# Second layer's experts in blocks of four groups of 32 rows, eight experts a turn

### What is the reference?

```python
def moe_ffn(t, router_w, router_b, w_gate, w_up, w_down, sh_gate, sh_up, sh_down):
    ...
    shared = (jax.nn.silu(t @ sh_gate) * (t @ sh_up)) @ sh_down
    def body(acc, blk):
        e, tok, w = blk
        xb = t[tok]
        hid = jax.nn.silu(xb @ w_gate[e]) * (xb @ w_up[e])
        yb = (hid @ w_down[e]) * w[:, None].astype(t.dtype)
        return acc.at[tok].add(yb), None
    out, _ = lax.scan(body, shared, (block_exp, slot_tok.reshape(n_blocks, MOE_BLOCK), slot_w.reshape(n_blocks, MOE_BLOCK)))
    return out
```

### Which lines change?

The plan of the second layer has blocks of four groups of 32 rows. Its lead-in has 4 blocks for eight experts, a turn has 3 blocks for eight experts, and there are 7 turns after the lead-in. Parts 4 to 7 of a turn use the same four places as parts 0 to 3. `load_behind` reloads places in the order in which the blocks free them, also within a turn and across turns. In both layers the first three experts are loaded from within `route`, as soon as the list of experts is there; the clearing of `x` and the constant part of `spot` are done on ScalarE in `route`, the parts of the weights on VectorE in `route`. With two tiles of tokens, the shared expert's first product is split around the routing's products.

```diff
-PLANS = (Plan([(0, 0), (0, 0), (1, 1), (1, 1), (2, 3)], [(0, 0), (1, 1), (2, 3)], 2),
-         Plan([(0, 0), (1, 1), (2, 3)], [(0, 1), (2, 3)], 1))
+PLANS = (Plan([(0, 0), (0, 0), (1, 1), (1, 1), (2, 3)], [(0, 0), (1, 1), (2, 3)], (SEQ + CTX) * TOPK),
+         Plan([(0, 0, 0, 1), (2, 2, 2, 3), (4, 4, 4, 5), (6, 6, 6, 7)], [(0, 0, 1, 2), (3, 3, 4, 5), (6, 6, 7, 7)], SEQ * TOPK))
...
+        self.groups = len(turn[0])
+        self.group_rows = P // self.groups
+        self.experts = max(max(b) for b in turn) + 1
+        self.cycles = self.experts // UNROLL
+        self.turns = NE // self.experts
...
+                @block.sync
+                def _(sp):
+                    sp.wait_ge(s_list, 1)
+                    for q in range(UNROLL - 1):
+                        self.load_expert(sp, layer, plan.listed_groups + q, q)
...
+                    zeros = self.k("ident")[:, 0:P].rearrange("p (a q) -> p a q", a=1).broadcast_to((P, D // P, P))
+                    for j in range(len(plan.turn)):
+                        act.activation(self.x[:, j, :].rearrange("p (c q) -> p c q", q=P), zeros, ACT.Copy, scale=0.0)
+                        act.activation(self.spot[:, j, 0:NT, 0:3], self.k("spot").rearrange("p (t w) -> p t w", w=3), ACT.Copy)
...
-                    for q in range(UNROLL):
-                        e = expert(None, q)
-                        if q == UNROLL - 1:
-                            sp.wait_ge(s_sd, n)
-                        gate_up(e, q)
-                        down(e, q)
-                        if q == 0:
-                            sp.wait_ge(s_x[0], 16)
+                    e = expert(None, UNROLL - 1)
+                    sp.wait_ge(s_sd, n)
+                    gate_up(e, UNROLL - 1)
+                    down(e, UNROLL - 1)
...
+                        def follow(place):
+                            used = [p for p in range(E) if last[p] == place and not (ends and p + UNROLL >= E)]
+                            return [(p % UNROLL, expert(before, p + UNROLL) if p + UNROLL < E else expert(turn, p + UNROLL - E)) for p in used]
...
-                            if of.quarters[0] == of.quarters[1]:
-                                mm = pe.matmul(ps[:, GUB, :], xT[:, of.j, c, :], gu[of.quarters[0]][:, c, :, :], start=(c == 0), stop=(c == KC - 1))
+                            if len(set(of.parts)) == 1:
+                                mm = pe.matmul(ps[:, GUB, :], xT[:, of.j, c, :], gu[of.parts[0] % UNROLL][:, c, :, :], start=(c == 0), stop=(c == KC - 1))
                             else:
-                                for h, q in enumerate(of.quarters):
-                                    mm = pe.matmul(ps[halves[h], GUB, :], xT[:, of.j, c, halves[h]], gu[q][:, c, :, :], start=(c == 0), stop=(c == KC - 1))
+                                for g, p in enumerate(of.parts):
+                                    mm = pe.matmul(ps[groups[g], GUB, :], xT[:, of.j, c, groups[g]], gu[p % UNROLL][:, c, :, :], start=(c == 0), stop=(c == KC - 1))
```

More of the change, by code:

```diff
@@ L62, with __init__ @@
 class Plan:
[L68 to L72, removed]
+    def __init__(self, first, turn, rows):
+        self.first, self.turn = first, turn
+        self.groups = len(turn[0])
[3 more added lines that the diff above has]
+        self.turns = NE // self.experts
+        self.more = -(-rows // 64 // len(turn)) + 1
@@ L73, in __init__ @@
         all_turns = [first] + [turn] * (self.turns - 1 + self.more + 1)
+        self.main = P * (len(first) + len(turn) * (self.turns - 1))
         self.place, self.room = np.zeros(NE), np.zeros(NE)
-        rank_h, over_h, rank_l, over_l = [], [], [], []
-        self.main = len(first) * 2 + len(turn) * 2 * (self.turns - 1)
+        rank_g, over_g, rank_l, over_l = [], [], [], []
+        size = [[sum(b.count(p) for b in blocks) for p in range(self.experts)] for blocks in (first, turn)]
+        big = [p for p in range(self.experts) if size[0][p] > max(size[1])]
@@ L77, in __init__ @@
+        small = [p for p in range(self.experts) if p not in big]
+        order = sorted(range(self.experts), key=lambda p: -size[1][p])
         for i, blocks in enumerate(all_turns):
-            halves = [q for b in blocks for q in b]
-            at = len(rank_h)
+            groups = [p for b in blocks for p in b]
+            at = len(rank_g)
             if i < self.turns:
-                ranks = [0, 1, NE - 2, NE - 1] if i == 0 else [2 + (self.turns - 1) * q + i - 1 for q in range(UNROLL)]
-                for q in range(UNROLL):
[L83 to L86, removed]
+                if i == 0:
+                    ranks = [big.index(p) if p in big else NE - len(small) + small.index(p) for p in range(self.experts)]
+                else:
+                    ranks = [len(big) + (self.turns - 1) * order.index(p) + i - 1 for p in range(self.experts)]
+                for p in range(self.experts):
+                    self.place[ranks[p]] = self.group_rows * (at + groups.index(p)) + 1
+                    self.room[ranks[p]] = self.group_rows * groups.count(p)
+                rank_g += [ranks[p] for p in groups]
+                over_g += [-1] * len(groups)
@@ L87, in __init__ @@
                 rank_l += ranks
-                over_l += [-1] * UNROLL
+                over_l += [-1] * self.experts
             else:
[L90 to L95, removed]
@@ L96, in __init__ @@
-        self.rank, self.over = np.array(rank_h + rank_l), np.array(over_h + over_l)
+                entry = [(i - self.turns) * len(turn) + b for b in range(len(turn))]
+                rank_g += [-1] * len(groups)
+                over_g += [entry[b] if g * self.group_rows < 64 else -1 for b in range(len(turn)) for g in range(self.groups)]
+                rank_l += [-1] * self.experts
+                over_l += [max([entry[b] for b in range(len(turn)) if turn[b][0] == p], default=-1) for p in range(self.experts)]
@@ L99 @@
+        self.listed_groups, self.loads = len(rank_g), len(rank_l)
+        self.rank, self.over = np.array(rank_g + rank_l), np.array(over_g + over_l)
 CONST = {}
[L100 to L101 removed]
+PLANS = (Plan([(0, 0), (0, 0), (1, 1), (1, 1), (2, 3)], [(0, 0), (1, 1), (2, 3)], (SEQ + CTX) * TOPK),
+         Plan([(0, 0, 0, 1), (2, 2, 2, 3), (4, 4, 4, 5), (6, 6, 6, 7)], [(0, 0, 1, 2), (3, 3, 4, 5), (6, 6, 7, 7)], SEQ * TOPK))
@@ L132, in const_table @@
             cols[f"{name}{dim}"] = v.reshape(NL, P, dim).transpose(1, 0, 2).reshape(P, NL * dim)
+    g4 = PLANS[1].groups
+    pairs = (np.stack([np.array([[1, P, -FAR, 0, 0], [TOPK, TOPK * P, -FAR, q < 64, q >= 64]]).reshape(-1) for q in range(P)]),
+             np.stack([np.array([[1, P, -FAR] + [0] * 3 * g4, [0] * 3 + [q // PLANS[1].group_rows == g for g in range(g4) for _ in range(3)], [1, P, -FAR - P] + [0] * 3 * g4]).reshape(-1) for q in range(P)]))
     for layer, plan in enumerate(PLANS):
-        for name, v in (("tab", np.concatenate([plan.place, plan.room])), ("rank", plan.rank), ("over", plan.over)):
-            cols[f"{name}{layer}"] = np.broadcast_to(v[None, :], (P, len(v)))
-    cols["half_first"] = np.broadcast_to(64 * np.arange(max(plan.halves for plan in PLANS))[None, :] + 1, (P, max(plan.halves for plan in PLANS)))
+        for name, v in (("tab", np.concatenate([plan.place, plan.room])), ("rank", plan.rank), ("over", plan.over), ("first", plan.group_rows * np.arange(plan.listed_groups) + 1), ("pair", pairs[layer])):
+            cols[f"{name}{layer}"] = np.broadcast_to(v, (P, v.shape[-1]))
     cols["excess"] = np.broadcast_to(64 * np.arange(8)[None, :], (P, 8))
@@ L382, in route_tables @@
     def route_tables(self, st, layer):
-        mine = [CONST[f"{name}{layer}"] for name in ("tab", "rank", "over")]
-        all_ = [CONST[name] for name in ("half_first", "excess")]
+        mine = [CONST[f"{name}{layer}"] for name in ("tab", "rank", "over", "first", "pair")]
+        all_ = [CONST["excess"]]
         n_mine, n_all = sum(n for _, n in mine), sum(n for _, n in all_)
@@ L1243, in experts @@
                 plan = PLANS[layer]
-                self.block_expert = self.sb(s0, "block_expert", [1, plan.halves + plan.loads], I32)
+                self.block_expert = self.sb(s0, "block_expert", [1, plan.listed_groups + plan.loads], I32)
                 self.turns = self.sb(s0, "turns", [1, 1], I32)
@@ L1254, in experts @@
                 self.place = self.sb(s0, "place_of_expert", [P, NT, NE])
-                self.route(layer, n, router, vT)
+                self.plan_turns(s0, layer, n)
+                self.route(layer, n, router, vT, mixed)
                 held.close()
@@ L1260, in experts, with route @@
                 self.ffn_end(layer, n, f, plan, self.outputs(carry))
-    def route(self, layer, n, router, vT):
+    def route(self, layer, n, router, vT, spare):
         nc, a, ps = self.nc, self.a, self.ps
@@ L1266, in route @@
             rb = router[1]
[L1267 to L1270, removed]
```

(133 more changed lines are left out.)

72 lines of the change are left out of this document (28 added, 44 removed).

### What did one profiled run look like?

The page is one execution under the profiler, slowest core; times in us unless marked ns, Lnnn a source line. Parts: engine busy times, 40 slices in busy tenths (PEclk is TensorE's granted clock), DMA queues, the critical chain, the costliest instruction groups (busy, mean ns, idle before and its releaser), DMA issues. The chain is left out here.

```text
span 2157.9 us, 25227 instructions
## 1 busy us (share of the span) xinstructions
PE 1884.8 (87%) x7456; PEld 893.9 (41%) x7456; DVE 828.5 (38%) x2631; ACT 446.3 (21%) x990; POOL 257.8 (12%) x349
## 2 busy tenths in 40 slices
PE   5999898889999999999939996676769999999996
PEld 1465554444444444444414444343433333333332
DVE  0353332454333333333236424453534434443433
ACT  2245442211111111111112113212111111111111
POOL 2002220011122212112100000122010000000000
PEclk8999999889999999999978899777889999999999
DMA  8033335055999999999967200435079999999992
GB/s 303 15 112 133 141 105 222 20 198 202 375 412 405 405 395 386 398 376 399 373 259 266 89 26 1 162 131 206 20 280 372 394 400 397 388 405 388 386 405 104
DMA packets 130348, 564.11 MB, mean 261 GB/s; under 512 B 24560, under 2 KB 26224, under 8 KB 78320
## 3 DMA queue, kind: packets, MB, share of 16 engines
q1 hardware_dynamic: 110752, 521.38, 60.8%
q0 software_dynamic: 19536, 41.98, 5.1%
HBM read 561.62 MB, written 30.51 MB: 274 GB/s over the span
## 5 line engine op out<-in xcount | busy, mean ns | idle before, releaser
L1706 PE MATMUL ps<-ring,x_T 128*128 128x512 f32 x576 | 258.2, 602 | 19.5 <-DMA ring<-in_exp_w_up 17.6
L1709 PE MATMUL ps<-ring_more,x_T 128*64 128x512 f32 x512 | 226.6, 595 | 0.0
L1709 PE MATMUL ps<-ring_last,x_T 128*64 128x512 f32 x512 | 226.6, 596 | 0.0
L1943 DVE TENSOR_TENSOR vT<-vT,ps 128x512 f32<-128x512 f32 x132 | 90.9, 688 | 282.2 <-PE ps L1789 282.2
L1789 PE MATMUL ps<-y,weights_of_slots 128*128 128x512 f32 x264 | 147.7, 643 | 22.4 <-DVE vT L1943 21.1
L1706 PEld LDWEIGHTS ps<-ring,x_T 128*128 128x128 f32 x576 | 107.6, 192 | 142.5 <-issue 142.4
L1972 ACT ACTIVATE silu<-ps 128x256 f32<-128x256 f32 x83 | 31.8, 383 | 623.5 <-PE ps L1709 371.3
L2021 ACT ACTIVATE y<-ps 128x512 f32<-128x512 f32 x166 | 90.1, 595 | 293.4 <-PE ps L1731 186.8
L1633 POOL TENSOR_TENSOR held<-const 128x1 f32<-128x1 f32 x136 | 26.1, 193 | 921.9 <-DVE from_row L1850 469.1
L1728 PE MATMUL ps<-ring,hidden_T 128*128 128x512 f32 x288 | 129.7, 593 | 0.0
L1709 PEld LDWEIGHTS ps<-ring_more,x_T 128*64 128x64 f32 x512 | 67.5, 137 | 129.5 <-issue 128.6
(11 more groups left out here) (377 smaller groups left out, 2597.5 us busy)
## 6 DMA issues: line engine op xcount, KB each, us to landing
ring<-in_exp_w_gate SPq DMA_DIRECT2D x64, 1024.0 KB, 11.1
ring<-in_exp_w_up SPq DMA_DIRECT2D x64, 1024.0 KB, 13.8
ring<-in_exp_w_down SPq DMA_DIRECT2D x64, 1024.0 KB, 16.9
ring<-in_ada_w SPq DMA_DIRECT2D x24, 2048.0 KB, 9.4
ring_more<-in_exp_w_gate SPq DMA_DIRECT2D x32, 1024.0 KB, 10.3
ring_more<-in_exp_w_up SPq DMA_DIRECT2D x32, 1024.0 KB, 13.0
ring_more<-in_exp_w_down SPq DMA_DIRECT2D x32, 1024.0 KB, 6.2
ring_last<-in_exp_w_gate SPq DMA_DIRECT2D x32, 1024.0 KB, 14.3
```

The lines of the kernel that those rows point to most:

```text
L1706: mm = pe.matmul(ps[:, GUB, :], xT[:, of.j, c, :], gu[of.quarters[0]][:, c, :, :], start=(c == 0), stop=(c == KC - 1))
L1709: mm = pe.matmul(ps[halves[h], GUB, :], xT[:, of.j, c, halves[h]], gu[q][:, c, :, :], start=(c == 0), stop=(c == KC - 1))
L1943: dve.tensor_tensor(f[:, t, cols], f[:, t, cols], ps[:, bank, :], ALU.add).then_inc(s_cba, 1)
```

### How long did it take before?

| | |
|---|---|
| median of 3 runs | 2163.49 us (2161.96 to 2167.2) |
| profiled execution | 2159.73 us, span 2157.9 us |
| TensorE busy | 1884.8 us (87%) |
| VectorE busy | 828.5 us (38%) |
| HBM read | 561.62 MB, 274 GB/s over the span |
| experts' blocks, both layers (silu of a block, L1972) | 83 |
| TensorE, 1600 to 2000 us | 385.67 us busy, granted clock 1.00 |

### Faster or slower?

About level: a run takes 0.47% less time than it did.

| | before | after |
|---|---|---|
| median | 2162.82 us (2157.6 to 2167.2, 8 runs) | 2152.39 us (2145.51 to 2156.14, 8 runs) |
| ratio | | 0.9953, 95% interval 0.9938 to 0.9968 |
| span of the profiled execution | 2157.9 us | 2153.7 us |
| TensorE busy | 1884.8 us | 1800.4 us |

The kernel became faster by 0.5%, about 10 us, where 47 us were forecast. TensorE has 84 us less to do, and most of that came back as waiting.

The account below looks back on a forecast made before the run. TensorE was taken to bound the second layer's expert stage before, DMA after. Turns 29, lead-in 17 and routing 6, less 5 for a longer last turn and waiting loads, gave 47 us: 2116 us predicted, range 2092 to 2146.

Parts of the forecast that it names:

- the place and the kind of the bound: Second layer's expert stage: TensorE sets the pace before the change, and the stage becomes bound by DMA after it.
- a block of four groups takes no longer than one of two halves: Second layer: four groups of 32 rows run side by side, so a block keeps its 16.56 us; 25 blocks replace 33.
- the counts fit the smaller rooms: Second layer: if counts don't fit, each turn of overflow costs about 62 us more, so 2178 us; slower overall at 0.12.
- The direction: Whole kernel: faster by over 0.3% at 0.84, within 0.3% at 0.04, slower at 0.12.
- a turn of eight experts was taken as 62 us, worth 29 us: Second layer's turns: 25.2 MB at 387 to 422 GB/s; 62 us against 66.2 us, 7 x 4.2 = 29 us.
- the lead-in, taken as one block less, 16.6 us: Second layer's lead-in: eight experts in four blocks, one block less than before, saving 16.6 us.
- 3 us less in each layer ahead of the first block: Routing of both layers: early loads of three experts and clearing and copying on ScalarE save about 3 us each, 6 together.
- the hold of the fourth place: Lead-in: the shared expert's place still holds the fourth load back; loads waiting for a place share a 5 us cost.
- a longer last turn: End of the second layer's turns: a cost, set at 5 us together with loads that wait for a place.
- the parts around the plan: Both layers, ahead of the first block: early loads and work moved to ScalarE, a gain of 6 us together.

### Why was the prediction wrong?

**The main cause of the measured outcome.** The weights of the second layer's experts come in at the full rate of the DMA engines, and before the change TensorE was only 3% slower than that. Eight experts took 66.2 us of TensorE; their 25.2 MB, with about 1 MB of gathered rows (2048 rows of 4 KB over eight sets of eight experts), took 62.4 to 64.2 us in every run that loaded all of them with less work for TensorE than that. The change took TensorE's part down to 49.7 us (three blocks of 16.56), but the turn of eight experts ended at 64.2 us, with the DMA engines 0.98 busy at 405 GB/s. The turns gained 14 us by this, and the stretch before them nothing. Three further runs show the floor. Halving the product with gate and up in the changed kernel left 62.4 us a turn (415 GB/s). The same cut in the kernel before left 64.0 us for eight experts (411 GB/s). Loading half of each reloaded down matrix, over all partitions and with all of TensorE's work, brought 58.4 us.

**Right: the place and the kind of the bound.** The forecast was that TensorE sets the pace before, that the DMA engines do after, and that a block of four groups takes no longer than one of two halves. TensorE set the pace before (a product every 16.56 us), four groups of 32 rows run side by side as two halves did (7.05 against 7.02 us), the counts fit the smaller rooms (25 blocks ran, no turn of overflow), and the stage became bound by DMA. The direction was right.

**Wrong in size: a turn of eight experts was taken as 62 us, worth 29 us.** It measured 64.2 us, worth 14 us. The bytes were taken as the weights alone and the rate partly from the best 20 us of the trace (422 GB/s). Over 400 us the rate was 405 GB/s, and the gathers go over the same engines: 26.2 MB at 405 GB/s are 64.7 us. Where a change brings the stage from 66 to a floor near 62, each 1% of error in the floor is about a seventh of the gain.

**Wrong: the lead-in, taken as one block less, 16.6 us, and as 3 us less in each layer ahead of the first block.** This was the largest step that failed. Until eight experts were done it took 117.1 us from the routing's first step, before 115.1: nothing was gained. Two things took the gain away.

- The first block was done 58.9 us after the routing's first step, before 52.6. Its gather began 2.1 us later (with the early loads and the plan of before it began 0.5 us earlier, so the slots of four groups and the longer list take the time) and took 8.55 us in place of 4.61.
- From there the kernel after had three more blocks and took 58.2 us, the kernel before four and took 62.5: 4.3 us less and not 16.6. The shared expert holds the fourth place until 1618.4 us. Under the plan of before the expert in that place is first needed by the third block; now the second block needs it. The reloads of the other places are issued behind that load, so from 1600 to 1620 us, where TensorE had freed two places, the engines moved 19 GB/s. The second block waited 6.9 us for its expert, and its product took 9.8 us in place of 7.05, part of it at half of the full clock (granted clock 0.50 in 1626 to 1630 us).

The forecast named the hold of the fourth place, but gave it, together with a longer last turn, 5 us. That the hold is the reason is read from the chain of waits; no run took it away. In the first layer the 3 us don't show either: from its routing's first step to the silu of its first block it took 62.8 us, before 61.0 (62.2 when the kernel before ran with half of its second layer's product).

**Wrong in sign: the parts around the plan.** With the new early loads, clearing and split shared product but the old plan, the kernel was slower than before by a ratio of 1.0049 (1.0030 to 1.0067), 10.6 us. The forecast gave these parts 6 us of gain. Of this 3.5 us are in the second layer's first gather: it took 8.9 us in place of 4.6 beside 9.4 MB of early loads, in place of 3.1 MB. The rest of the shared product delayed the list of experts by 2 us, and the moved clearing and copying won that back, so the gather began 35.2 us after the routing's first step, before 35.7. Taking the early loads alone back from the changed kernel changed the time by less than the runs can tell (2153.79 against 2152.39 us). The other 7 us of the 10.6 stay unexplained. By the two ratios, 0.9953 / 1.0049, the new plan by itself is worth about 21 us; by the traces of the second layer (603.7 against 619.2 us) 15.5 us.

**The sum.** Forecast were 29 + 17 + 6 - 5 = 47 us. The traces of the second layer have 14.0 from the turns, -2.0 from the routing and lead-in and nothing from the tail, 12 us in all; the timed runs have 10.4 for the whole kernel.

### What carries over to other kernels?

Before saving work on the engine that is full, work out from the longest window of the trace how far the next resource is from full: here the DMA engines stood at 0.96 in the turns, and so about 4% of them could be won, however much TensorE was relieved. The change won 3.0% (66.2 to 64.2 us), and with a product halved besides it was 5.7% (62.4 us), as the share then went to 1.01: the estimate is good to a per cent or two, and far below what the saved work promised. Count every byte that goes over the same engines, gathers too, and take the rate of a long stretch, not of the best one. A lead-in that skips blocks of compute needs its experts sooner: look which place each block waits for and what holds that place. Transfers that are issued early run beside the small gather that the first block waits for.

### What did the runs show of the hardware that was not expected?

- Transfers over 64 partitions are slow. With half of the down matrices loaded into partitions 0 to 63 the core moved 289 GB/s in 1700 to 2000 us at a DMA share of 0.90, with the same bytes over 128 partitions 372 GB/s at 0.92. Page "DMA: Bandwidth & Descriptors" of the Trainium skill, section "The descriptor swizzle", has engines 0 to 7 write partitions 0 to 63 in a 128-partition transfer, and these go through the even ports; by that, the 64-partition transfers used half of the ports. The lower rate points the same way, but no run here shows which ports were used.
- The rate from HBM. The turns held 405 GB/s over 400 us and 415 GB/s over 380 us with TensorE lightened, at a DMA share of 0.98 and 1.01. The same page, section "Where 436 GB/s comes from", puts the ports' ceiling at 435 GB/s and says that the HBM side binds such loads at about 358. With one core active, the traces are above the second figure and below the first, and the measurement decides.
- Four products of 32 rows took no longer than one of 128. Four started within 0.02 us and the next four 0.43 us later. Page "TensorE: Matmul & The Clock Gate" of the Trainium skill, part 3, gives 2.38 times for three such products; here a block's 7.05 us against 7.02 us for two halves and 6.97 us for a block of one expert means four products in the time of one.
- The granted clock fell with the waits, from 1.00 in the turns before to 0.89 after. After a wait of 13 us the next product with gate and up took 9.6 us in place of 7.05, part of it at half of the full clock (2.4 GHz). What it cost the turns no run shows; with the DMA engines 0.98 busy it can't have been much.
